# Layer 0 of a two-layer encoder: low parts on VectorE, normalisation on GpSimd, first up pair interleaved

## The chip, the cores and the metric

One Trainium2 chip, 8 cores, one program on all of them. Each core computes one window of the output: five windows of the prompt (512 tokens) and three of the sample (two sequences of 256 tokens). Time is the device time in microseconds of the slowest core, the median over several runs.

## The reference, cut to what matters

Two layers (`DEPTH = 2`), width 1024, 8 query heads on 2 key heads of 64, a convolution mixer of 512 channels, FFN of 2816 with a gate. Per layer:

```python
a = rmsnorm(h, attn_norm_g[i]); z = a @ w_in[i]
q, k, v, gb, gc, u = jnp.split(z, SPLITS, axis=-1)
q = apply_axial_rope(rmsnorm(q, q_norm_g[i]), cos, sin)      # same for k
o_attn = bidir_gqa(q, k, v)                                  # softmax(q k^T * scale) v
o_conv = gb * dwconv3(gc * u, mix_conv_w[i])
mixed = concatenate([rmsnorm(o_attn, attn_out_g[i]), rmsnorm(o_conv, conv_out_g[i])])
h = h + mixed @ w_out[i]
f = dwconv3(rmsnorm(h, ffn_norm_g[i]) @ w_up[i], ffn_conv_w[i])
g, up = jnp.split(f, 2, axis=-1)
h = h + (jax.nn.silu(g) * up) @ w_down[i]
h = h + jax.nn.sigmoid(h @ w_ple_gate[i]) * (p[i] @ w_ple_proj[i])
```

All arrays are float32.

## The kernel before, in words

Layer 0 is computed by every core for all 512 tokens (channels on the partitions, tokens along the free dimension); layer 1 only for the core's own 108 columns, except keys and values. Layer 0 reaches float32 accuracy by splitting: a value is rounded to float32r (`w_hi`, `in_hi`), the rest is kept as a second float32r value (`w_lo = raw - w_hi`), and a product is three matmuls: hi by hi, lo by hi, hi by lo (L503 to L505). Layer 1 multiplies float32 directly (L513).

The work of TensorE is a list of **jobs**. A job computes 128 output channels from 8 tiles of 128 inputs (11 for `w_down`), one **piece** per tile; in layer 0 a piece is 3 matmuls. Job number g goes to side "A" (even) or "B" (odd), use g // 2; side A accumulates in bank psA, B in psB. In layer 0: jobs 0 to 5 are keys, queries and values, 6 to 17 the mixer's inputs (q = g - 6; per mixer tile j the parts 3j, 3j+1, 3j+2), 18 to 25 the output projection, 26 on the up projection in pairs (A gate, B value; the first pair is 26, 27, the second 28, 29), later down and gate jobs. The banks are halves: most jobs use the first 512 columns, the pairs of odd i the second, and an output job both.

A weight passes through: SyncE loads `raw` (ring of 3 in layer 0; the load of job g waits for the low part of g - 3), ScalarE makes `w_hi` (`w_high`, L859; waits for job g - 3 to be done, as there are three buffers), then GpSimd (L1182) or VectorE (L1296) makes `w_lo` (`w_low`). `POOL_LOWS = 28`: GpSimd makes the low parts 1 to 27, VectorE 0 and from 28 on. Each engine calls its `w_low` at fixed places of its program; every engine runs its instructions strictly in the order written, and they meet by semaphores only. `ready(s, l, k)` is TensorE's wait ahead of a job: its low part, and that VectorE has emptied the bank's last user (`emptied`).

Stages of layer 0, in order: input norm and jobs 0 to 7 with the factors of the heads woven in (`factor_sums`, `factor_root` on ScalarE, `factor_inverse` on VectorE, `factor_turn`, `factor_high`, `factor_low`, `factor_spread`: an RMS factor is summed over partitions, turned and spread by small matmuls). Each pair of heads r = 0 to 4 is scaled (`z_scale`), turned by rotary tables (`z_sines` and `z_rope` on VectorE, `z_cosine` on GpSimd, the swap by DMA) and split (`z_high`, `z_low`). Then 16 **units** of attention, n = 0 to 15, each two tiles t of 128 queries against 512 keys. In a unit TensorE does: `scores` of unit n+1, `turn(n, 0)` (transposes probabilities into psD), a piece, `turn(n, 1)`, three pieces, `weigh(n)` (times V), a last piece. Beside it VectorE does: maxima of the next unit (`top_of`, L1605, then its scaling L1608), `pt_low` (L1622), `norm` (reciprocal L1614 and product L1617), mixer steps (`mixer_gate`, `mixer_sides` with the taps L1482 and L1486, `mixer_end`), and `o_out` (L1688). ScalarE does the exponentials (`exp`), `pt_high`, the centre tap, the copy `o_low`, `w_high`. V is transposed at (7, 3), that is in job 7 after tile 3, into psD[:, 0:512], the place of `turn(n, 0)`, so TensorE waits for V's low part before unit 0:

```python
                pe.wait_ge(v_lo.sem, v_lo.done(l, 0))
```

Then the output projection. For each job m = 0 to 7 VectorE multiplies both halves by their factors (L1724, L1728; the second empties the bank), adds both to `h` (L1731, L1734), ScalarE makes `in_hi`, VectorE `in_lo` (L1298) and the sum of squares (L1337). The first up jobs wait tile by tile for `in_lo` (job 26, `phase=1`); the sums, the turn and the spread of the FFN factor stand in job 27 after its tiles 0, 1 and 2. Each pair of up jobs is emptied, convolved (centre tap on ScalarE, side taps on VectorE, L1770 and L1774), gated by Silu, multiplied on GpSimd (L1257).

The lines that change and how they are called:

Of the kernel before, what the change touches and what calls it, by code (L numbers as in the profile page):

```python
# [27 lines left out]
P = 128  # L28
# [63 lines left out]
POOL_LOWS = 2 * AT_UP[0] + 2  # L92
# [79 lines left out]
def trunk_program(nc, x, p_all, p_win, w_in, w_out, w_up, w_down, w_gate, w_proj, vec, tables, tables_own,  # L172
                  sines_from, mats, spread_of, flags_of, valid_of, y):
    with ExitStack() as ctx:
# [30 lines left out]
        eps, warm = sb("eps", [P, 1]), sb("warm", [P, 1])  # L205
        flags = sb("flags", [P, N_FLAGS])
        top, neg_top, total, inv_total = (sb(n, [P, 4]) for n in ("top", "neg_top", "total", "inv_total"))
# [68 lines left out]
        scored, topped, neg_topped, exped = (event(n, nq) for n in ("scored", "topped", "neg_topped", "exped"))  # L276
# [211 lines left out]
        def _(pe):  # L488
# [88 lines left out]
            def turn_v(l):  # L577

                pe.wait_ge(emptied["B"].sem, emptied["B"].done(l, JOB_V[l][1]))
                for t in range(NB):  # L580
                    mm = nc.tensor.transpose(ps["D"][:, t * P:(t + 1) * P], v_rows(l)[:, t * P:(t + 1) * P], ident)
# [64 lines left out]
            for l in range(DEPTH):  # L646
# [74 lines left out]
                pe.wait_ge(v_lo.sem, v_lo.done(l, 0))  # L721
# [3 lines left out]
                for n in range(UNITS[l]):  # L725
                    if n + 1 < UNITS[l]:
                        scores(l, n + 1)
                    turn(l, n, 0)
# [5 lines left out]
                    for _ in range(PIECES[l][n] - 1 - BEFORE_WEIGH[l]):  # L734
# [50 lines left out]

                def down_pieces(f, s, k, kts, first=False):
# [49 lines left out]
        def _(act):  # L836
# [5 lines left out]
            act.wait_ge(eps_set, 1)  # L842
# [19 lines left out]
            def factor_root(l, f, bank, n, columns):  # L862
# [3 lines left out]
                if f >= 2:  # L866
                    act.wait_ge(f_inverted.sem, f_inverted.done(l, f - 2))
                nc.scalar.activation(f_root[f % 2][0:rows, 0:2 * b], ps[bank][0:rows, T:T + 2 * b], ACT.Sqrt,
                                     bias=eps[0:rows, 0:1], scale=1.0 / n).then_inc(f_rooted.sem, 1)
# [41 lines left out]
            def v_high(l):  # L911
                act.wait_ge(v_turned.sem, v_turned.done(l, 0))
                nc.scalar.copy(v_hl[:, :, :, 0:HEAD_DIM],
                               ps["D"][:, 0:T].rearrange("p (t g d) -> p t g d", g=N_KV, d=HEAD_DIM)
# [1017 lines left out]
```

## Time and profile before

| | us |
|---|---|
| median of 3 runs | 922.28 (919.69 to 923.62) |
| the profiled execution | 923.63 |
| its span, slowest core (3) | 921.8 |
| spans of the 8 cores | 913.7 to 921.8 |
| TensorE matmul busy | 869.0 (94%), 4640 instructions |
| VectorE busy | 537.3 (58%), 989 |
| ScalarE busy | 338.1 (37%), 595 |
| GpSimd busy | 149.1 (16%), 116 |

Busy times come from one profiled execution. Matmuls overlap, so a busy TensorE is not one at its peak. The granted clock of TensorE is 1.00 at 2.4 GHz and 0.50 at 1.2 GHz. "Idle before, releaser" of an instruction is the time in which its engine stood before it, and what it waited for.

### The profile page before, as it was taken

What the parts mean: (1) busy time and instruction counts of PE and PEld (TensorE: products, weight loads), DVE (VectorE), ACT (ScalarE), POOL (GpSimd) and SP (SyncE); (2) the same over time, 40 slices, a digit from 0 to 9 for tenths busy, and PEclk for the clock granted to TensorE, in tenths of its full rate; (3) what the DMA queues carried; (4) which work ended last, traced back from release to release, by engine and by line L of the source; (5) the groups of instructions that cost most, each with busy time, mean ns of one, the idle gap of its engine ahead of it and who ended that gap; (6) DMA issues with size and microseconds to landing.
All of it is one profiled execution on the core that took longest, in us unless ns stands there. A gap on an engine that the chain in (4) does not pass through costs nothing.

```text
span 921.8 us, 12280 instructions; the slowest of 8 cores (913.7 to 921.8 us)
## 1 busy us (share of the span) xinstructions
PE 869.0 (94%) x4640; PEld 728.8 (79%) x4640; DVE 537.3 (58%) x989; ACT 338.1 (37%) x595; POOL 149.1 (16%) x116
## 2 busy tenths in 40 slices
PE   4996998979989999999999999999999989999998
PEld 3775877857767888888888888887775889999998
DVE  4368889895875666653266666443356874542521
ACT  5334555662334344421144444322223362321210
POOL 2246122333420111100011111000131010100100
PEclk9798999997998999999999999999999997999999
DMA  8133011011322332333133333332118745897961
GB/s 262 64 104 113 23 47 46 24 50 43 114 69 69 102 104 92 118 114 94 64 92 92 98 108 126 114 126 69 46 69 301 227 134 168 270 345 245 322 232 39
DMA packets 31452, 113.84 MB, mean 124 GB/s; under 512 B 4986, under 2 KB 5370, under 8 KB 31138
## 3 DMA queue, kind: packets, MB, share of 16 engines
q1 hardware_dynamic: 31394, 113.07, 38.5%
q8 instruction: 37, 0.61, 0.3%
q14 instruction: 21, 0.17, 0.1%
HBM read 111.30 MB, written 0.44 MB: 121 GB/s over the span
## 4 chain that ended last, share of the span: by engine, by line
PE 74%; DVE 17%; ACT 4%; issue 3%; DMA 1%; SPq 0%; POOL 0%; DVEq 0%; ACTq 0%
PE psA L513 10%; PE psB L513 9%; PE psA L503 8%; PE psB L503 8%; PE psA L504 8%; PE psA L505 8%; PE psB L505 8%; PE psB L504 8%; DVE top L1605 2%; DVE pt_lo L1622 2%; DVE h L1731 1%; DMA h<-in_x 1%; PE psD L821 1%; PE psC L821 1%; DVE conv_out L1482 1%
## 5 line engine op out<-in xcount | busy, mean ns | idle before, releaser
L859 ACT CAST w_hi<-raw 128x1024 fp32r<-128x1024 f32 (+1 forms) x94 | 102.9, 1096 | 112.7 <-PE psA L505 64.9
L503 PE MATMUL psA<-in_hi,w_hi 128*128 128x512 f32 x280 | 116.2, 415 | 16.9 <-DVE in_lo L1298 16.7
L503 PE MATMUL psB<-in_hi,w_hi 128*128 128x512 f32 x280 | 115.7, 413 | 0.0
L504 PE MATMUL psA<-in_lo,w_hi 128*128 128x512 f32 x280 | 111.6, 398 | 0.0
L505 PE MATMUL psA<-in_hi,w_lo 128*128 128x512 f32 x280 | 111.4, 398 | 0.0
L504 PE MATMUL psB<-in_lo,w_hi 128*128 128x512 f32 x280 | 111.0, 397 | 0.0
L505 PE MATMUL psB<-in_hi,w_lo 128*128 128x512 f32 x280 | 111.0, 396 | 0.0
L1296 DVE TENSOR_TENSOR w_lo<-raw,w_hi 128x1024 fp32r<-128x1024 f32 (+1 forms) x67 | 89.1, 1330 | 6.5 <-ACT w_hi L859 6.4
L1182 POOL TENSOR_TENSOR w_lo<-raw,w_hi 128x1024 fp32r<-128x1024 f32 x27 | 67.9, 2515 | 154.3 <-ACT w_hi L859 154.3
L1120 ACT ACTIVATE mix<-mix,vc 128x512 f32<-128x512 f32 (+1 forms) x88 | 48.9, 555 | 115.1 <-DVE mix L1360 110.9
L503 PEld LDWEIGHTS psA<-in_hi,w_hi 128*128 128x128 f32 x280 | 54.2, 193 | 30.5 <-issue 13.3
L1257 POOL TENSOR_TENSOR mix<-mix 128x512 f32<-128x512 f32 x22 | 28.3, 1288 | 286.3 <-DVE mix L1774 286.3
L505 PEld LDWEIGHTS psA<-in_hi,w_lo 128*128 128x128 f32 x280 | 54.0, 193 | 11.8
L503 PEld LDWEIGHTS psB<-in_hi,w_hi 128*128 128x128 f32 x280 | 53.8, 192 | 11.8 <-issue 1.3
L505 PEld LDWEIGHTS psB<-in_hi,w_lo 128*128 128x128 f32 x280 | 53.7, 192 | 11.6
L504 PEld LDWEIGHTS psB<-in_lo,w_hi 128*128 128x128 f32 x280 | 54.0, 193 | 10.9 <-issue 1.0
L504 PEld LDWEIGHTS psA<-in_lo,w_hi 128*128 128x128 f32 x280 | 54.2, 194 | 10.5 <-issue 0.7
L513 PE MATMUL psA<-own_in,raw 128*128 128x108 f32 x480 | 60.0, 276 | 1.2 <-DVE mix_win L1362 1.2
L513 PE MATMUL psB<-own_in,raw 128*128 128x108 f32 x480 | 59.9, 275 | 0.2 <-DVE mix L1362 0.2
L1770 DVE SCALAR_TENSOR_TENSOR mix<-mix,vc 128x512 f32<-128x512 f32 (+1 forms) x88 | 47.3, 538 | 21.4 <-ACT mix L1120 21.4
L513 PEld LDWEIGHTS psA<-own_in,raw 128*128 128x128 f32 x480 | 56.8, 192 | 2.1 <-issue 1.8
L513 PEld LDWEIGHTS psB<-own_in,raw 128*128 128x128 f32 x480 | 56.6, 192 | 0.4 <-issue 0.4
(241 smaller groups left out, 1547.3 us busy)
## 6 DMA issues: line engine op xcount, KB each, us to landing
raw<-in_w_up SPq DMA_DIRECT2D x88, 512.0 KB, 3.7
raw<-in_w_down SPq DMA_DIRECT2D x32, 704.0 KB, 5.6
raw<-in_w_in SPq DMA_DIRECT2D x36, 512.0 KB, 5.0
raw<-in_w_out SPq DMA_DIRECT2D x16, 512.0 KB, 4.0
raw<-in_w_gate SPq DMA_DIRECT2D x16, 512.0 KB, 6.4
h<-in_x SPq DMA_DIRECT2D x4, 512.0 KB, 10.1
mix<-in_w_proj SPq DMA_DIRECT2D x2, 1024.0 KB, 6.8
mix<-mix SPq DMA_DIRECT2D x20, 64.0 KB, 2.0
```

What stands on the lines that cost most here:

```text
L503: nc.tensor.matmul(out, hi_w, hi, start=first, stop=False)
L504: nc.tensor.matmul(out, hi_w, lo, start=False, stop=False)
L505: return nc.tensor.matmul(out, lo_w, hi, start=False, stop=last)
L513: return nc.tensor.matmul(out[:, 0:own.shape[-1]], raw[ring_of(l, s, k)][:, kt * P:(kt + 1) * P], own, start=first, stop=last)
L821: mm = nc.tensor.matmul(ps[out][:, 0:n_own], proj_raw[:, w], (p_raw, p_own)[l][:, kt * n_own:(kt + 1) * n_own], start=kt == 0, stop=kt == ...
L859: nc.scalar.copy(w_hi[g % PARTS][:].rearrange("p k n -> p (k n)")[:, 0:n], raw[ring_of(l, s, k)][:, 0:n]).then_inc(hi_made[s].sem, 1)
L1120: nc.scalar.activation(segs(l, up_out[side][:, 0:n_own]), taps(l, up_in[side], 1), ACT.Copy, scale=vc[:, l, c:c + 1]).then_inc(up_centre[s ...
L1182: nc.gpsimd.tensor_tensor(w_lo[i][:].rearrange("p k n -> p (k n)")[:, 0:n], raw[ring_of(l, s, k)][:, 0:n], w_hi[i][:].rearrange("p k n -> ...
L1257: nc.gpsimd.tensor_tensor(up_out[1] if l == 0 else act_own[:, n, :], up_out[0][:, 0:n_own], up_out[1][:, 0:n_own], ALU.mult).then_inc(prod ...
L1296: ins = nc.vector.tensor_tensor(dst, src, hi.bitcast(F32), ALU.subtract)
L1605: nc.vector.reduce_max(top[rows, c:c + 1], ps["C"][rows, t * T:(t + 1) * T], AX_X).then_inc(topped.sem, 1)
L1770: nc.vector.scalar_tensor_tensor(out, taps(l, buf, 0), vc[:, l, c:c + 1], out, ALU.mult, ALU.add).then_inc(up_left[side].sem, 1)
```

## The change

Seven things, all in layer 0 unless said. (1) GpSimd makes the low parts 1, 2 and 20 to 28, VectorE 3 to 19 and from 29 on; where the two take turns, the one waits for the other's last low part on that side. (2) The product of the probabilities with the inverse total goes from VectorE to GpSimd, in both layers; VectorE keeps the reciprocal (`invert`). (3) The scale of the scores is put into the factor of the queries (`eps_q`), so the negated maximum is one instruction. (4) V is transposed into psB[:, 512:1024], and its low part is awaited at `weigh(0)`. (5) In unit 0 of layer 0 one piece stands ahead of `turn(0, 0)`. (6) Sines, rotation and parts of head pair 3 move behind the first maxima. (7) `first_pair` runs the up jobs 26 and 27 tile by tile in turns, and the FFN factor's steps go into job 28, after its tiles 0, 2 and 4.

```diff
-POOL_LOWS = 2 * AT_UP[0] + 2
+POOL_LOWS = [1, 2, *range(2 * (AT_OUT + 1), 2 * AT_UP[0] + 3)]
+DVE_LOWS = [g for g in range(3, JOBS) if g not in POOL_LOWS]
...
+        turned_v = ps["B"][:, 512:512 + T]
...
             def weigh(l, n):
...
+                if n == 0:
+                    pe.wait_ge(v_lo.sem, v_lo.done(l, 0))
...
-                pe.wait_ge(v_lo.sem, v_lo.done(l, 0))
...
+                    early = PIECES[l][n] - 1 - BEFORE_WEIGH[l] if n == 0 else 0
+                    for _ in range(early):
+                        next_piece()
                     turn(l, n, 0)
...
+                def first_pair():
+                    for s in "AB":
+                        ready(s, l, AT_UP[0])
+                    made = (in_lo_made, in_hi_made)[l]
+                    for kts in (range(KT - 1), (KT - 1,)):
+                        for kt in kts:
+                            pe.wait_ge(made.sem, made.done(l, (1 - l) * KT + kt))
+                            for s in "AB":
+                                mm = in_piece(s, l, AT_UP[0], kt)
+                                if kt == KT - 1:
+                                    mm.then_inc(job_done[s].sem, 1)
...
-                        first = f == 0 and i == 0
-                        in_job("A", l, AT_UP[f] + i, phase=1 if first else None)
-                        in_job("B", l, AT_UP[f] + i,
-                               between={0: ffn_sums, 1: lambda: factor_turn(l, F_FFN[l], "C", n_own),
-                                        2: lambda: factor_spread(l, F_FFN[l], "C", n_own)} if first else {})
+                        if f == 0 and i == 0:
+                            first_pair()
+                            continue
+                        in_job("A", l, AT_UP[f] + i,
+                               between={0: ffn_sums, 2: lambda: factor_turn(l, F_FFN[l], "C", n_own),
+                                        4: lambda: factor_spread(l, F_FFN[l], "C", n_own)} if f == 0 and i == 1 else {})
+                        in_job("B", l, AT_UP[f] + i)
...
         # ScalarE: z_high(3) moves behind v_high; exp with scale=1.0
...
         # GpSimd
+                def norm(n, t):
+                    c, no = 2 * (n % 2) + t, q_no(n, t)
+                    rows = slice(0, QT[l])
+                    pool.wait_ge(inverted.sem, inverted.done(l, no))
+                    a = probs[rows, n % 2, t, :]
+                    nc.gpsimd.tensor_scalar(a, a, inv_total[rows, c:c + 1], None, ALU.mult).then_inc(normed.sem, 1)
                 if l == 0:
-                    for cosines in ((), (), (0, 1), (2,), (3,), (4,), ()):
-                        w_low(l)
-                        for r in cosines:
-                            z_cosine(l, r)
+                    for r in range(5):
+                        z_cosine(l, r)
+                    for t in range(TILES):
+                        norm(0, t)
...
                 for n in range(UNITS[l]):
-                    for q in ended_before(l, n):
-                        w_low(l)
+                    if n + 1 < UNITS[l]:
+                        for t in range(TILES):
+                            norm(n + 1, t)
...
         # VectorE: w_low after the sums of the input, after the empties of jobs 0 and 1,
         # after z_factor_low(0), after z_scale(2), (3), (4), and after z_rope(3)
...
-                    nc.vector.reduce_max(top[rows, c:c + 1], ps["C"][rows, t * T:(t + 1) * T],
-                                         AX_X).then_inc(topped.sem, 1)
-                    dve.wait_ge(topped.sem, topped.done(l, no))
-                    nc.vector.tensor_scalar(neg_top[rows, c:c + 1], top[rows, c:c + 1], -SCALE, None,
-                                            ALU.mult).then_inc(neg_topped.sem, 1)
+                    nc.vector.tensor_reduce(neg_top[rows, c:c + 1], ps["C"][rows, t * T:(t + 1) * T], AX_X, ALU.max,
+                                            negate=True).then_inc(neg_topped.sem, 1)
...
                 if l == 0:
                     pads(l, [conv_in])
+                    z_sines(l, 3)
                     dve.wait_ge(padded.sem, padded.done(l, 0))
                     mixer_step(0)
-                    z_low(l, 3)
                 for t in range(TILES):
-                    norm(0, t)
+                    invert(0, t)
                 if l == 0:
                     v_low(l)
+                    z_rope(l, 3)
+                    w_low(l)
                     mixer_step(1)
...
                     if l == 0 and n == 0:
+                        z_low(l, 3)
                         z_rope(l, 4)
...
                     for q in ended_within(l, n):
                         if q % 3 == 2:
                             mixer_step(q)
+                    for q in ended_before(l, n):
+                        w_low(l)
+                    if n + 1 == UNITS[l]:
+                        w_low(l)
...
                         up_empty(f, i, 0)
                         if l == 0 and i:
                             up_low(f, i - 1)
-                        w_low(l)
+                        if f or i:
+                            w_low(l)
                         up_taps(f, i, 0)
                         up_empty(f, i, 1)
                         w_low(l)
```

`ended_before(l, n)` holds the mixer jobs q whose last piece was in unit n - 1: q = 2 for n = 2, then 3 at 4, 4 at 5, 5 at 7, 6 at 8, 7 at 10, 8 at 12, 9 at 13, 10 at 15. Piece number p (5 to a unit) belongs to job 8 + p // 8.

## Rows read from the trace of the kernel before

**Rows 1.** waits of TensorE, 20 to 300 us: total us, times, longest.

```profile
PE psD L622 <- DVE pt_lo L1622: 9.6, 7, 2.1
PE psC L597 <- DVE v_hl L1434: 7.3, 1, 7.3
PE psA L503 <- DVE in_lo L1298: 3.9, 2, 3.7
PE psA L503 <- DVE mix_lo L1298: 2.3, 1, 2.3
PE psC L552 <- DVE f_inv L1322: 2.0, 1, 2.0
PE psD L552 <- DVE f_inv L1322: 2.0, 1, 2.0
```

**Rows 2.** stretches: length, each engine's busy us (count), granted clock, DMA, GB/s.

```profile
62.60:66.00 3.40, 3.40 (x9) 2.72 (x10) 2.34 (x4) 1.76 (x4) 0.55 (x1) 0.51 0.51 96
89.50:93.30 3.80, 3.80 (x11) 3.11 (x12) 2.42 (x6) 0.59 (x1) 0.27 (x1) 0.50 0.43 138
93.30:204.90 111.60, 102.03 (x552) 83.90 (x551) 97.39 (x194) 65.91 (x135) 30.16 (x15) 0.98 0.13 39
97.60:104.04 6.44, 6.44 (x36) 5.24 (x35) 4.83 (x12) 4.45 (x10) 0.00 (x0) 1.00 0.01 3
216.00:229.60 13.60, 13.60 (x41) 10.32 (x40) 4.56 (x7) 2.64 (x5) 3.56 (x2) 0.51 0.00 0
264.00:272.80 8.80, 5.09 (x22) 3.77 (x22) 7.15 (x10) 3.43 (x5) 1.26 (x1) 1.00 0.20 60
274.20:284.50 10.30, 10.30 (x32) 7.92 (x31) 3.94 (x8) 3.56 (x6) 0.00 (x0) 0.50 0.07 10
```

**Rows 3.** timeline, VectorE: start, us, instruction, [idle before].

```profile
56.16 4.87 DVE L1427 TENSOR_TENSOR k_lo<-zcos,k_hi 64x512 fp32r<-64x512 f32 x4 [2.19 <-ACT k_hi L898]
...
86.48 2.37 DVE L1617 TENSOR_SCALAR probs<-probs,inv_total 128x512 f32<-128x512 f32 x1
...
110.45 2.37 DVE L1482 SCALAR_TENSOR_TENSOR conv_out<-conv_in,vc,conv_out 128x512 f32<-128x512 f32 x1 [0.62 <-ACT conv_out L931]
```

**Rows 4.** timeline, GpSimd.

```profile
109.87 2.40 POOL L1182 TENSOR_TENSOR w_lo<-raw,w_hi 128x1024 fp32r<-128x1024 f32 x1 [20.10 <-ACT w_hi L859]
```

**Rows 5.** groups, whole span: busy us, mean ns; last row ns min/median/max.

```profile
L1296 DVE TENSOR_TENSOR w_lo<-raw,w_hi 128x1024 fp32r<-128x1024 f32 x51 | 63.2, 1239 | 3.3 <-ACT w_hi L859 3.3
...
L1617 DVE TENSOR_SCALAR probs<-probs,inv_total 128x512 f32<-128x512 f32 x32 | 22.4, 701 | 1.1
...
L1688 DVE TENSOR_TENSOR mix<-psD,o_low 64x256 f32<-64x256 f32 x16 | 6.6, 415 | 4.7 <-ACT o_low L1078 4.5
...
L1257 POOL TENSOR_TENSOR mix<-mix 128x512 f32<-128x512 f32 x22 | 28.3, 1288 | 286.3 <-DVE mix L1774 286.3
...
L1239 POOL MEMSET sum_c<- 128x512 f32 x1 | 0.5, 519 | 0.0
...
L1617 DVE TENSOR_SCALAR probs<-probs,inv_total x40: 485/488/2617, 85.2 to 752.2; 128x512 f32<-128x512 f32 x32, 108x512 f32<-108x512 f32 x8
```

**Rows 6.** timeline, TensorE, `weigh(0)`.

```profile
95.95 0.28 PE L622 MATMUL psD<-pt_hi,v_hl 128*128 128x256 f32 x1
```

**Rows 7.** timeline, VectorE, last output job.

```profile
268.59 0.68 DVE L1724 TENSOR_TENSOR conv_out<-psB,mix 128x512 f32<-128x512 f32 x1
269.19 0.68 DVE L1728 TENSOR_TENSOR conv_in<-psB,mix 128x512 f32<-128x512 f32 x1
...
271.98 0.75 DVE L1298 SCALAR_TENSOR_TENSOR in_lo<-h,vc,in_hi 128x512 fp32r<-128x512 f32 x1 [0.79 <-ACT in_hi L1108]
```

**Rows 8.** timeline, TensorE, starts of up jobs 28 and 30.

```profile
285.61 0.39 PE L503 MATMUL psA<-in_hi,w_hi 128*128 128x512 f32 x1
...
296.49 0.39 PE L503 MATMUL psA<-in_hi,w_hi 128*128 128x512 f32 x1
```

**Rows 9.** timeline, ScalarE, copy of the FFN factor.

```profile
280.06 0.58 ACT L881 COPY r_in<-psC 128x512 f32<-128x512 f32 x1 [2.07 <-PE psC L558]
```

More of the change, by code:

```diff
@@ L205, in trunk_program @@
         eps, warm = sb("eps", [P, 1]), sb("warm", [P, 1])
+        eps_q = sb("eps_q", [P, 1])
         flags = sb("flags", [P, N_FLAGS])
-        top, neg_top, total, inv_total = (sb(n, [P, 4]) for n in ("top", "neg_top", "total", "inv_total"))
+        neg_top, total, inv_total = (sb(n, [P, 4]) for n in ("neg_top", "total", "inv_total"))
         h_own, own_in = sb("h_own", [P, KT, W_OWN]), sb("own_in", [P, KT, W_OWN])
@@ L733, in _ @@
                     weigh(l, n)
-                    for _ in range(PIECES[l][n] - 1 - BEFORE_WEIGH[l]):
+                    for _ in range(PIECES[l][n] - 1 - BEFORE_WEIGH[l] - early):
                         next_piece()
@@ L980, in _ @@
                     nc.scalar.activation(warm[:], eps[:], ACT.Exp)
-                    z_high(l, 3)
                     w_high(l)
@@ L1045, in _ @@
                     v_high(l)
+                if l == 0:
+                    z_high(l, 3)
                 w_high(l)
@@ L1167, in _ @@
         def _(pool):
-            for e in (*lo_made.values(), summed, z_cos, product, h_next[0], in_sum[1]):
+            for e in (*lo_made.values(), summed, z_cos, normed, product, h_next[0], in_sum[1]):
                 e.open(pool)
             nc.gpsimd.memset(eps[:], EPS).then_inc(eps_set, 1)
-            ahead = [0]
+            nc.gpsimd.memset(eps_q[:], EPS / SCALE ** 2).then_inc(eps_set, 1)
+            lows = iter(POOL_LOWS)
             def w_low(l):
-                g = ahead[0]
-                if l or g == POOL_LOWS:
+                if l:
                     return
-                ahead[0] += 1
+                g = next(lows)
                 (s, k), n, i = slot_of(g), weight_tiles_of(g) * P, g % PARTS
+                if g > 2 and g - 2 not in POOL_LOWS:
+                    pool.wait_ge(lo_made[s].sem, lo_made[s].done(l, k - 1))
                 pool.wait_ge(hi_made[s].sem, hi_made[s].done(l, k))
@@ L1204, in _ @@
                 if l == 0:
-                    ahead[0] += 1
                     w_low(l)
@@ L1235, in _ @@
                 for n in range(UNITS[l]):
-                    for q in ended_before(l, n):
-                        w_low(l)
+                    if n + 1 < UNITS[l]:
+                        for t in range(TILES):
+                            norm(n + 1, t)
                     if n == 0:
@@ L1248, in _ @@
                 add_square(7, sum_c)
-                for m in range(8):
+                for g in POOL_LOWS[3:]:
                     w_low(l)
@@ L1301, in _ @@
             in_made, mix_made = (in_hi_made, in_lo_made), (mix_hi_made, mix_lo_made)
-            ahead = [POOL_LOWS]
+            lows = iter(DVE_LOWS)
             def w_low(l):
-                g = ahead[0]
-                if l or g == JOBS:
+                if l:
                     return
-                ahead[0] += 1
+                g = next(lows, None)
+                if g is None:
+                    return
                 (s, k), n, i = slot_of(g), weight_tiles_of(g) * P, g % PARTS
-                if g < POOL_LOWS + 2:
+                if g - 2 not in DVE_LOWS:
                     dve.wait_ge(lo_made[s].sem, lo_made[s].done(l, k - 1))
@@ L1552, in _ @@
                         z_scale(l, r)
-                    z_sines(l, 3)
-                    z_rope(l, 3)
+                        w_low(l)
                 else:
@@ L1699, in _ @@
                             mixer_step(q)
+                    for q in ended_before(l, n):
+                        w_low(l)
+                    if n + 1 == UNITS[l]:
+                        w_low(l)
                 for n in range(TILES, N_OUT_FIRST):
@@ L1787, in _ @@
                             up_low(f, i - 1)
-                        w_low(l)
+                        if f or i:
+                            w_low(l)
                         up_taps(f, i, 0)
```

30 lines of the change are left out of this document (15 added, 15 removed).

## The prediction

> **What bounds the kernel now.** I read the span and the granted clock first, then the waits of TensorE in layer 0, then the stretches by clock, then the timelines. TensorE is busy nearly everywhere; what can be won is where it stands still, and the half clock that follows. Between 20 and 300 us the six largest waits come to some 27 us, and VectorE releases every one [rows 1]. Three are long for one instruction: 7.3 us for V's low part, 3.7 for the last low part of the first up input, and seven waits of `weigh` for `pt_lo`, 9.6 together. After such a stop the clock is granted at half (1.2 instead of 2.4 GHz): 3.8 us after the V wait, 13.6 after the two waits around 205 to 215, 10.3 after the wait at 269 [rows 2]. At half clock a stretch loses half its length, so these cost 1.9, 6.8 and 5.2 us more.
>
> Why VectorE is late: instructions with two SBUF inputs stand still while GpSimd computes a low part. The mixer's left tap starts at 110.45 and takes 2.37 us, where an undisturbed instruction of its kind and size, `in_lo` at 271.98, takes 0.75; four `k_lo` take 4.87, one normalisation 2.37 against a median of 0.488 [rows 3, 5, 7]. GpSimd's `w_lo` runs 109.87 to 112.27, and the blocked tap ends just after it [rows 4]. The Trainium skill, "SBUF — State Buffer", section "Who interferes with whom", has it so: the first to start holds the shared ports for its whole instruction. That speaks against this change at one point: GpSimd's new normalisation reads SBUF too.
>
> **Part 1, low parts and normalisation.** VectorE gains 17 low parts (jobs 3 to 19) at 1.24 us, 21.1 us; GpSimd does 11 instead of 27. VectorE loses 32 normalisations in layer 0 (median 0.488, 15.6 us) and the scaling of each maximum. So VectorE's own work hardly falls; the blocks of 1.2 to 2.1 us go, and smaller ones come. GpSimd's normalisation of 128x512 is not in the trace. Lower bound: its 128x512 memset, 0.52 us; upper: its two-input 128x512 product, 1.29 [rows 5]. I take 0.85, between, as one input is read rather than two. By the Trainium skill, "GPSIMD Engine Reference", "Elementwise — side-by-side cycle accounting", one-input work is bound at 1.03 cycles an element, an estimate of 0.45 us plus dispatch; the total would then be about 1 us better.
>
> *Projections (20 to 82 us).* The seven low parts placed here mostly fall into VectorE's waits. Only the one after `z_scale(2)` matters: `k_lo` shrinks from 4.87 to about 2.8, the low part adds 1.2, so the inverse that TensorE awaits (2.0 us of wait) is 0.8 earlier. A wait of 1.2 instead of 2.0 probably keeps the full clock, saving half of 3.4 us [rows 1, 2], 1.7. The first scores then wait about 0.5 for the fourth scaling. Net -2.0.
>
> *Start of attention.* V turned in its own bank and awaited only at `weigh` takes away the 7.3 us wait. What is late next is VectorE on its way to `pt_lo`: two maxima, sines 3, one mixer, two inverts, V low, rope 3, low part 9, mixer with gate, two maxima and two `pt_lo`, 12 long instructions at about 0.7 plus 1.2, with some 1.5 of GpSimd blocks. Laid end to end from the second maximum (about 76.9) they end near 87.5. So `weigh(0)` starts near 87.5 instead of 95.95 [rows 6], 8.4 earlier including the 2.0 above. Then some is given back: `z_low(3)`, `z_rope(4)` and `z_high(4)` now stand between `weigh(0)` and `weigh(1)`, and the norms block them: about 2. One stop of 1.8 before `weigh(3)` goes, with its slow clock: -1. At `weigh(4)` I have -7.5 in all.
>
> *The later units.* A unit takes TensorE 6.44 us [rows 2]. VectorE was busy 97.4 us in 93.3 to 204.9, or 6.1 for each of 16 units, and unevenly. Normalisations with their blocks leave (22.4 us in layer 0 [rows 5]), some 8 us of blocks on taps and pads leave, ten low parts (12.4) come, and blocks by norms come (at most 32 of 0.85 would be 27; I take a third, 9, since maxima and `pt_lo` read PSUM): 88 us, 5.5 for each of the 16 units, under the 6.44. So the remaining 7.9 us of waits for `pt_lo` (9.6 less 1.8) fall to about 0.8: -7.1. But a new wait comes. VectorE issues `w_low(g)` after `o_out(n)`, hence after `weigh(n)`; behind it on VectorE stand the next maxima. Job 11's first piece follows `weigh(4)` directly: the copy and the addition of the output (0.42 [rows 5], the copy estimated alike), then 1.24 with hand-overs, makes 2.2 us. Job 16 stands so behind `weigh(12)`, with the mixer's sides ahead: 2.9. Job 13: 0.9. That is +6.0, and one fall of the clock +1.7. The other seven have a spare 0 to 2 us. Bounds of these waits: 0 (TensorE late anyway) and 13 (two more jobs late, each wait with a clock fall). Net of the later units +0.6; attention in all -6.9.
>
> *Output projection.* Low parts 18 and 19 (2.5 us) stand before `mix_lo`, against one 2 us block that goes: the 2.3 us wait becomes one for `w_lo(18)`. The factor wait (2.0) shrinks to about 1.4, and the half clock of 13.6 us may not come. If it does not, the addition chain starts 4.7 earlier; its cadence is VectorE's, with GpSimd still in it. Ends 0 and -5.2; I take -2.5.
>
> **Part 2, the first up pair.** Before, A runs from 264.0 up to its last tile, stands 3.7, and ends the pair with B at 285.61 [rows 1, 2, 8]. After, TensorE waits for both banks ahead of the first piece. B's bank is emptied by the product that starts at 269.19 [rows 7], so it stands from 263.9 to about 269.9: 6 us instead of 3.7. The last `in_lo` (271.98 [rows 7], about 1.3 later since GpSimd now makes low part 28 then) is no longer awaited. The next pair runs undisturbed from 285.61 to 296.49 [rows 8], so 16 pieces take 10.9; with about 2.2 of half clock the pair ends at 283.0, 2.6 earlier. Then the cost: the FFN sums, turn and spread stand in job 28, behind 11 us of products that had no need to wait for them. `r_in`, copied at 280.06 [rows 9], is copied near 288.2. Only then do VectorE's first empty and, after ScalarE's tap, two taps and the second empty run, and behind them low part 29, done at about 294.3; its high part is queued behind the same tap. TensorE ends job 28 at 290.2 and stands 4.1 us, then 1.7 for the clock. Job 29 ends near 301.5 against 296.49 [rows 8]: **+5.0**. Bounds: +3 (no clock fall) and +8 (jobs 30 and 31 late too). Later pairs have room in VectorE.
>
> **Part 3, layer 1.** Eight normalisations leave VectorE, which paces its attention: -1, bounds -3 and +1 (one more hand-over before each turn). Scale folded into the query factor, one-instruction negated maximum, a second epsilon: nothing beyond that, GpSimd's memset is ahead of all work.
>
> **Sum.** -6.9 - 2.5 + 5.0 - 1.0 = -5.4. The profiled execution took 923.6 (span 921.8); 918.2 for it. It lies 1.3 above the median of 922.28, so the forecast is **917** us.
>
> **Rivals.** (1) *Low parts late on VectorE, slower.* Place: the units where `w_low` follows `o_out`. For: VectorE is strictly in order and GpSimd had these parts ready ahead. Against: only three of ten jobs have no spare time. If two more are late by 1.5 and all five waits bring a half clock, the waits cost 6 + 3 + 8.5 = 17.5 instead of 7.7, so 917 + 9.8, about 927. It decides against the kernel from some 13 us on. (2) *The two cancel.* The half clock in the output projection stays (+2.5) and the up pair costs 7 (+2): 921.5. For: the waits there only shrink. (3) *The start is worth more.* The output projection keeps its clock (-2.5), and the up stage costs 1.5 to 2 as TensorE reaches it with more slack: 911. Against: its chain follows from the order of instructions. (4) *The early V release does nothing*: `weigh` would stand for `pt_lo` until 94; 923. For: VectorE is the releaser either way; against: the blocks removed.
>
> **How the numbers follow.** Forecast 0.38, rival 1 0.22, rival 2 0.20, rival 3 0.15, rival 4 0.05. The forecast alone spans 913 to 921. The range 908 to 928 takes in rivals 1 to 3. Outside plus or minus 0.5% (917.7, 926.9; less cannot be told from no change): faster 0.3 of the forecast case and all of rival 3, 0.45; slower from rival 1 and tails, 0.18; the same 0.37.
>
> **What would show it.** Right: no wait for `v_hl`; `weigh(0)` near 87.5; a wait of TensorE for VectorE's `w_lo` behind `weigh(4)` and `weigh(12)`; about 6 us of wait at 264 less the shift, released by the product into `conv_in`; a wait of 4 us for `w_lo` at job 29. Wrong: GpSimd's normalisation over 1.3 us, `pt_lo` waits still near 9 us, or no wait at job 29.

## The result and the profile after

The changed kernel takes 928.17 us (median of 16 runs, beside 921.73 for the kernel before in the same set). The ratio is 1.0057, with a 95% interval from 1.0043 to 1.0072: 5.3 us slower. The forecast was 917.0 us, faster. The profiled execution took 927.12 us.

The cores' spans lie between 916.8 and 925.3 us. Core 6 is the slowest and the one read below (span, mean granted clock):

```profile
core 6: 925.3 us, clock 0.972
```

The first section of the profile's page, one line. Against the kernel before, VectorE (DVE) lost 26 us of work and GpSimd (POOL) gained 26, as the change means it; TensorE (PE) is no better off:

```profile
PE 867.3 (94%) x4640; PEld 726.8 (79%) x4640; DVE 511.2 (55%) x925; ACT 336.1 (36%) x595; POOL 175.5 (19%) x141
```

The waits of TensorE, 20 to 300 us, total, times, longest. This list answers [rows 1]:

```profile
PE psB L507 <- DVE w_lo L1332: 8.5, 4, 3.7
PE psA L507 <- DVE conv_in L1767: 7.4, 3, 6.3
PE psA L507 <- DVE w_lo L1332: 6.5, 3, 3.6
PE psA L507 <- DVE mix_lo L1334: 3.0, 2, 1.8
PE psD L628 <- DVE pt_lo L1654: 1.7, 2, 1.5
PE psC L549 <- DVE sum_h L1485: 1.7, 1, 1.7
PE psD L556 <- DVE f_inv L1358: 1.0, 1, 1.0
```

V's 7.3 us and eight of the 9.6 us for `pt_lo` are gone. In their place stand 15.0 us for VectorE's low parts (`w_lo`), of which nothing was there before, and 6.3 us for one emptied bank. From TensorE's timeline: start, duration, instruction, and in brackets the idle time ahead of it with its releaser. The first row answers [rows 6], the next four are jobs 11, 13, 16 and 18, the last two the first up pair and job 29:

```profile
84.88 0.39 PE L628 MATMUL psD<-pt_hi,v_hl 128*128 128x256 f32 x1 [0.28 <-DVE pt_lo L1654]
...
115.76 0.50 PE L507 MATMUL psB<-in_hi,w_hi 128*128 128x512 f32 x1 [2.04 <-DVE w_lo L1332]
...
140.17 0.50 PE L507 MATMUL psB<-in_hi,w_hi 128*128 128x512 f32 x1 [1.83 <-DVE w_lo L1332]
...
176.13 0.80 PE L507 MATMUL psA<-in_hi,w_hi 128*128 128x512 f32 x1 [3.64 <-DVE w_lo L1332]
...
200.56 0.50 PE L507 MATMUL psA<-mix_hi,w_hi 128*128 128x512 f32 x1 [2.17 <-DVE w_lo L1332]
...
262.97 0.77 PE L507 MATMUL psA<-in_hi,w_hi 128*128 128x512 f32 x1 [6.31 <-DVE conv_in L1767]
...
287.18 0.50 PE L507 MATMUL psB<-in_hi,w_hi 128*128 128x512 f32 x1 [3.73 <-DVE w_lo L1332]
```

**The account by stages.** The start of a core and the clock differ by some us from core to core, so one core of each trace is a poor account. I took from TensorE's timeline of all eight cores the first product, the first and last `weigh` of each layer, the first output product and the up pairs, and the median of each difference (us):

| stage | before | after | change | forecast |
|---|---|---|---|---|
| first product to `weigh(0)` | 83.3 | 69.7 | -13.7 | -8.4 |
| `weigh(0)` to `weigh(4)` | 27.4 | 27.7 | +0.4 | +0.9 |
| `weigh(4)` to `weigh(15)` | 77.9 | 83.9 | +6.0 | +0.6 |
| `weigh(15)` to the end of the output projection | 57.2 | 59.7 | +2.5 | -2.5 |
| from there to the third up pair | 33.9 | 38.1 | +4.2 | +5.0 |
| from there to layer 1's `weigh(0)` | 443.9 | 445.1 | +1.1 | 0 |
| layer 1, `weigh(0)` to `weigh(3)` | 15.2 | 21.2 | +6.0 | -1.0 |
| from there to the end | 166.0 | 164.8 | -1.2 | 0 |

These add to +5.3 against the forecast's -5.4; medians of stages need not add up to a span, and the median core's grew by 4.1. Attention of layer 0 came out near the forecast, -7.3 for -6.9, though by two errors of 5 us that nearly cancel. The sign was lost in two other terms: layer 1, off by 7, and the output projection, off by 5.

The ratios are taken over the executions with an undisturbed clock alone and the medians over all, and as e1 to e4 and g1 to g4 below met chips on which the kernel before itself took 952.9 and 962.1 us, mostly by cores 0 to 3, their totals are held against these two and decide nothing alone, and their stages are medians of cores 4 to 7.

**Layer 1.** Three engines between `weigh(1)` and `weigh(2)`, after:

```profile
744.48 3.11 POOL L1243 TENSOR_SCALAR probs<-probs,inv_total 108x512 f32<-108x512 f32 x2 [2.05 <-DVE inv_total L1649]
747.55 0.42 POOL L1267 TENSOR_TENSOR sum_h<-sum_h,sq 128x108 f32<-128x108 f32 x1
...
748.06 0.29 ACT L910 ACTIVATE sq<-mix_win 128x108 f32<-128x108 f32 x1 [3.02 <-POOL sum_h L1267]
748.38 0.34 ACT L1103 COPY o_low<-psD 64x216 f32<-64x216 f32 x1
...
748.75 0.54 DVE L1728 TENSOR_TENSOR mix_win<-psD,o_low 64x108 f32<-64x108 f32 x2 [3.69 <-ACT o_low L1103]
...
752.85 0.37 PE L628 MATMUL psD<-pt_hi,v_hl 128*128 128x216 f32 x1 [1.55 <-DVE pt_lo L1654]
```

GpSimd works 3.11 us on two normalisations; its addition of a square stands behind them; ScalarE's next square waits 3.02 for that addition, with the copy of `o_low` queued behind; VectorE waits 3.69 for the copy, with the next maxima behind. At the end TensorE waits: it stands 4.2 us between `weigh(0)` and `weigh(3)` of this layer on core 6, where it stood 1.1 before. The size of the piece is in the groups (busy us, mean ns, then idle):

```profile
L1243 POOL TENSOR_SCALAR probs<-probs,inv_total 128x512 f32<-128x512 f32 x32 | 53.3, 1676 | 55.7 <-DVE inv_total L1649 55.7
...
L1243 POOL TENSOR_SCALAR probs<-probs,inv_total 108x512 f32<-108x512 f32 x8 | 12.4, 1566 | 18.3 <-DVE inv_total L1649 18.3
```

1.57 to 1.68 us, where VectorE took 0.49 [rows 5]. My upper bound of 1.29, the two-input product of the same size, was too low.

### The profile page after: what moved, and what is told of

It reads as the page before. It is cut to its first block, busy times and chain, and to the rows that moved or that the text cites. A ratio compares the mean times of both kernels' runs of the same rounds, so it can differ in the third digit from the quotient of the medians.

```text
span 925.3 us, 12244 instructions; the slowest of 8 cores (916.8 to 925.3 us)
## 1 busy us (share of the span) xinstructions
PE 867.3 (94%) x4640; PEld 726.8 (79%) x4640; DVE 511.2 (55%) x925; ACT 336.1 (36%) x595; POOL 175.5 (19%) x141
## 4 chain that ended last, share of the span: by engine, by line
PE 75%; DVE 14%; ACT 5%; issue 3%; POOL 1%; DMA 1%; SPq 0%; DVEq 0%; ACTq 0%
PE psA L517 9%; PE psB L517 9%; PE psA L507 9%; PE psB L507 8%; PE psB L509 8%; PE psB L508 8%; PE psA L509 8%; PE psA L508 8%; DVE w_lo L1332 2%; DVE h L1770 1%; POOL probs L1243 1%; DMA h<-in_x 1%; ACT probs L1042 1%; PE psD L844 1%; PE psC L844 1%
## 5 line engine op out<-in xcount | busy, mean ns | idle before, releaser
L1332 DVE TENSOR_TENSOR w_lo<-raw,w_hi 128x1024 fp32r<-128x1024 f32 (+1 forms) x83 | 109.4, 1319 | 6.5 <-ACT w_hi L882 6.1
L1243 POOL TENSOR_SCALAR probs<-probs,inv_total 128x512 f32<-128x512 f32 (+1 forms) x40 | 65.7, 1654 | 73.9 <-DVE inv_total L1649 73.9
L517 PE MATMUL psA<-own_in,raw 128*128 128x108 f32 x480 | 61.9, 277 | 2.7 <-DVE mix_win L1398 2.0
L517 PE MATMUL psB<-own_in,raw 128*128 128x108 f32 x480 | 62.1, 280 | 0.2 <-DVE mix L1398 0.2
L517 PEld LDWEIGHTS psB<-own_in,raw 128*128 128x128 f32 x480 | 58.6, 197 | 0.4 <-issue 0.3
```

What stands on the lines that cost most here:

```text
L517: return nc.tensor.matmul(out[:, 0:own.shape[-1]], raw[ring_of(l, s, k)][:, kt * P:(kt + 1) * P], own, start=first, stop=last)
L1243: nc.gpsimd.tensor_scalar(a, a, inv_total[rows, c:c + 1], None, ALU.mult).then_inc(normed.sem, 1)
L1332: ins = nc.vector.tensor_tensor(dst, src, hi.bitcast(F32), ALU.subtract)
```

## The experiments

Stage times below are medians over the cores as above.

### Layer 1's normalisations back on VectorE (e1, f1)

```diff
 def norm(n, t):                     # GpSimd
+    if l == 1:
+        return
...
 def invert(n, t):                   # VectorE, after the reciprocal
+    if l == 1:
+        dve.wait_ge(inverted.sem, inverted.done(l, no))
+        nc.vector.tensor_scalar(a, a, inv_total[rows, c:c + 1], None, ALU.mult).then_inc(normed.sem, 1)
```

> The changed kernel, but in layer 1 the eight products of the probabilities with the inverse total are on VectorE again (layer 0 keeps them on GpSimd). Theory 1: layer 1's attention lost about 6 us because GpSimd takes 1.6 us for one product, and its sums of squares stand behind two of them; so this run is 5 to 7 us under the changed kernel (about 921, ratio to before 0.998 to 1.002), and layer 1's attention takes as long as before. Rival: the two clock phases differ by chance; then at most 2 us less.

Measured: 951.0 us beside 952.9. From the first to the last of layer 1's four weighs it is 14.6 us. The same edit on another chip:

> The kernel after (928.2) with layer 1's eight normalisations back on VectorE; all else stays. Theory (on GpSimd the normalisation takes 1.6 us instead of 0.49, and two of them stand ahead of the squares and their sum that the next inverse needs): the four weighs of layer 1 lie 14.6 us apart from first to last instead of 21.2 (as e1_norm_l1_dve had it), so 928.2 - 6.5 = 921.7, the same as before within 0.5%. Rival (layer 1's loss comes from the state in which TensorE reaches it, the clock above all, and is made up again in the rest of the layer): the span of the four weighs shrinks, but the time stays above 926.

Measured: 920.5 us beside 923.7, ratio 0.9953 (0.9923 to 0.9984), against the full change's 1.0057. The weighs span 14.6 us on every core, 0.6 less than before, so the other edits had a little to win here. The two ratios differ by 9.6 us and the stage by 6.6. Of the other 3, which are within the intervals, 2.3 lie in layer 0's units, where the two kernels are the same (109.4 for 111.7; the clock, see below). In the trace of f1 the same place reads:

```profile
738.17 0.49 DVE L1655 TENSOR_SCALAR probs<-probs,inv_total 108x512 f32<-108x512 f32 x1
...
738.77 0.56 DVE L1655 TENSOR_SCALAR probs<-probs,inv_total 108x512 f32<-108x512 f32 x1
...
739.14 0.29 ACT L910 ACTIVATE sq<-mix_win 128x108 f32<-128x108 f32 x1 [0.59 <-POOL sum_h L1269]
...
739.83 0.54 DVE L1734 TENSOR_TENSOR mix_win<-psD,o_low 64x108 f32<-64x108 f32 x2 [0.50 <-ACT o_low L1103]
```

ScalarE waits 0.59 for the sum and VectorE 0.50 for `o_low`, instead of 3.02 and 3.69. The loss in the stage is theirs. Around it two small differences cancel: `weigh(0)` of layer 1 comes 1.6 us sooner after the third up pair (443.4 instead of 445.1), and from the last `weigh` to the end it is 1.6 longer (166.4 instead of 164.8).

### Is it the place in the queue, or the duration? (f2)

```diff
 for n in range(UNITS[l]):           # GpSimd
-    if n + 1 < UNITS[l]:
+    if l == 0 and n + 1 < UNITS[l]:
         for t in range(TILES): norm(n + 1, t)
     ... add_square(...)
+    if l and n + 1 < UNITS[l]:
+        for t in range(TILES): norm(n + 1, t)
```

> The kernel after with one order changed on GpSimd: in layer 1's units it adds the squares first and then normalises the next unit's probabilities (after: the other way round). Theory (the place in the queue is what costs, ScalarE's o_low copy and VectorE's o_out standing behind GpSimd's sum): most of the 6.5 us of layer 1 come back, the four weighs lie 16 to 17 us apart, and the time is near 924. Rival (the duration of 1.6 us is what costs, wherever it stands, as TensorE's weigh then waits for the probabilities instead): 20 us or more apart, and 927 to 930.

Measured: 925.0 us beside 923.7, ratio 1.0002 (0.9971 to 1.0032). The weighs of layer 1 span 21.9 us, more than the 21.2 of the kernel after. So in this stage my theory fell and the rival held. The time as a whole came out lower than the rival's 927, with 161.5 us from the last `weigh` to the end instead of 164.8; but single cores of f3, which has the order of after, show anything from 161.3 to 167.1 there, so I don't put that to the order. From the trace of f2, core 2:

```profile
745.69 3.17 POOL L1243 TENSOR_SCALAR probs<-probs,inv_total 108x512 f32<-108x512 f32 x2
...
745.61 0.54 DVE L1731 TENSOR_TENSOR mix_win<-psD,o_low 64x108 f32<-64x108 f32 x2 [1.27 <-ACT o_low L1103]
...
747.31 0.59 PE L612 MATMUL psD<-mat,probs 108*128 108x108 f32 x4 [1.23 <-POOL probs L1243]
748.92 0.59 PE L612 MATMUL psA<-mat,probs 108*128 108x108 f32 x4 [0.80 <-POOL probs L1243]
...
754.57 0.93 PE L612 MATMUL psD<-mat,probs 108*128 108x108 f32 x4 [2.15 <-POOL probs L1243]
```

The queue behind `o_low` is indeed gone (VectorE waits 1.27, not 3.69), but the normalisations now start later and TensorE waits for them itself, 1.23, 0.80 and 2.15 us. A unit of layer 1 took 4.0 to 6.2 us before; 3.1 us of GpSimd lie on its cycle in either order.

### All normalisations back on VectorE (e2)

As e1, with `l in (0, 1)`.

> The changed kernel with all 40 products on VectorE again, in both layers; all other parts of the change stay. Theory 1: GpSimd's product (1.6 us, holding up two-input instructions of VectorE) also costs in layer 0: 2 to 4 us less than with layer 1 alone restored, about 918. Rival: in layer 0 the products are hidden behind TensorE, and VectorE, with 10 low parts more, is the bound; then equal to or up to 3 us slower than with layer 1 alone restored.

Measured: 949.5 us beside 952.9. `weigh(0)` to `weigh(15)` takes 107.1 us, against 111.7 after, layer 1 14.6. So with the low parts on VectorE, GpSimd's normalisations cost 4.6 us in layer 0's units as well, part of it by the clock: it is 0.95 to 0.98 there in e2 and 0.94 on most cores after. The total shows less of it, as `weigh(0)` comes 73.4 us after the first product, 1.9 later than in e1.

### The first up pair as before (e3, f3)

The pair's A pieces and then its B pieces, the FFN factor's steps between the B pieces, and low part 28 on VectorE, as in the lines with a minus of the change.

> The changed kernel with the first up pair as before: job 26, then job 27 with the FFN factor's steps in it, and low part 28 on VectorE after its first empty. Both theories: the wait of 6.3 us for the emptied bank becomes one of 3.7 for the last low part, the wait of 3.7 for low part 29 goes; 4 to 6 us less than the changed kernel, about 923 (ratio 1.000 to 1.002). If the pair is worth less than 2 us the step of my sum that cost it at +5.0 was right only by chance of the clock.

Measured: 951.9 us beside 952.9; it is within the spread of that chip and tells little. Again, on the other chip:

> The kernel after with the first up pair as before: A's pieces and then B's, the FFN factor's sums and turn between B's pieces, and the pair's low part on VectorE where it was. Theory (the interleaved pair pushes the FFN factor, the first emptying and low part 29 back, and costs the 5.0 us that the two traces show): 928.2 - 5.0 = 923.2, no wait of 3.7 us for w_lo at job 29. Rival (the 5 us are only moved, the up stage being held by VectorE's emptying anyway): 926 to 929, with the waits turning up at jobs 29 to 31.

Measured: 922.7 us beside 923.7, ratio 0.9967 (0.9937 to 0.9997). From the end of the output projection to the third up pair the eight cores take 33.1 us in the median, 38.1 in the kernel after: the 5 us are real and stay won; the two ratios to the kernel before differ by 8, each known to some 3 us or less. In f3, core 6, the one stop left in this stretch is that of before, and no wait for `w_lo` follows:

```profile
260.11 0.50 PE L507 MATMUL psA<-in_hi,w_hi 128*128 128x512 f32 x1 [3.69 <-DVE in_lo L1332]
```

### The low parts back on GpSimd (e4)

Parts 3 to 19 in their old places of GpSimd's queue, behind the two normalisations of a unit; all else as after.

```diff
-POOL_LOWS = [1, 2, *range(2 * (AT_OUT + 1), 2 * AT_UP[0] + 3)]
+POOL_LOWS = [*range(1, 2 * AT_UP[0] + 3)]
...
     if n + 1 < UNITS[l]:            # GpSimd
         for t in range(TILES): norm(n + 1, t)
+    for q in ended_before(l, n):
+        w_low(l)
```

> The changed kernel with the low parts 3 to 19 on GpSimd at their old places, behind the products of the same unit (GpSimd keeps the products). Theory 1 (low parts late on VectorE cost TensorE some 8 to 11 us in units 4, 7, 12 and at the output projection): those waits go, but GpSimd then does two products (3.1 us) and a low part (2.4) in a row, and blocks VectorE; I expect a net loss of 0 to 5 us against the changed kernel. Rival: the move of the low parts is itself the mistake; then 5 us or more faster than the changed kernel.

Measured: 944.9 us beside 952.9, the lowest of e1 to e4. The rival held. `weigh(0)` to `weigh(15)` takes 96.9 us (96.7 to 97.0 on all eight cores), 14.8 less than after and 9 less than before; `weigh(0)` comes 74.9 us after the first product instead of 69.7. So what I took for the heart of the change, the low parts moving to VectorE, wins 5 us ahead of the attention and loses 15 in it, some 10 at full clock, where the waits for `w_lo` are 9.1, and 5 by the clock behind them (read in the part on the later units).

### The gains alone (f4)

f1, f3 and e4 in one kernel.

> Low parts 3 to 19 back on GpSimd, layer 1's normalisations back on VectorE, and the first up pair as before; what stays of the change is the early release of V's bank with its low part awaited only at weigh, the new order ahead of the attention, one-instruction maxima, and GpSimd's normalisation in layer 0. Theory (the three parts' prices add: 14.8 us for the low parts, read from e4_lows_on_gpsimd between weigh(0) and weigh(15), 6.5 for layer 1, 5.0 for the up pair): 928.2 - 26.3 = 902. Rival (the 14.8 are given back in part, since e4's output projection then has GpSimd's low parts in VectorE's way again, and its first weigh is up to 5 us later): 908 to 914. A further rival, that the start's gain itself disappears without the low parts on VectorE: weigh(0) back near 95 and 917.

Measured: **901.03 us** (899.88 to 902.73) beside 923.7, ratio 0.9733 (0.9684 to 0.9783). It beats both kernels. The sum of the prices gave 902. That it fits so well is partly luck: the start gives back 4.5 us (`weigh(0)` 74.2 us after the first product), which the sum had left out, and the output projection wins 2.5, which it had left out as well. The sum started from the kernel after on another chip, too: by the ratios (1.0057 and 0.9733) the three parts are worth 30 us, not 27. `weigh(0)` to `weigh(15)` takes 96.75 us on all eight cores, 6.45 for each of 15 intervals, which is the 6.44 that an unhindered unit took before [rows 2]. TensorE's waits in that stretch, 84 to 196 us, are nearly empty:

```profile
PE psD L628 <- DVE pt_lo L1660: 3.6, 2, 2.1
PE psA L507 <- DVE mix_lo L1340: 2.3, 1, 2.3
PE psA L612 <- POOL probs L1243: 1.0, 4, 0.4
PE psD L612 <- POOL probs L1243: 0.8, 1, 0.8
```

### Which part carries the gain (g1, g2)

g1 is the kernel before with layer 0's `norm` on GpSimd and nothing else; g2 is f4 with all normalisations on VectorE, so with the early release of V.

> The kernel before, with one part of the change alone: layer 0's 32 normalisations on GpSimd (VectorE still takes the inverses; low parts, V, up pair and layer 1 stay as before). Theory (it is these normalisations leaving VectorE that shortened the units in f4_gains_alone, 96.8 us from weigh(0) to weigh(15) instead of 106.0): the same 97 to 98 here, weigh(0) still 83 us after the first product, and 921.7 - 9 = 912.7. Rival (the units got shorter in f4 because VectorE came out of the early V release with a lead, not through the normalisations): 104 or more for the units, and 920 to 923.

Measured: 949.1 us beside 962.1. The units take 100.7 us (97.8 to 101.5), between theory and rival: these normalisations alone give 5 of the 9 us that f4 wins there. And `weigh(0)` comes 75.3 us after the first product, not 83, which neither theory had. TensorE's timeline of g1 shows where it comes from:

```profile
80.46 0.50 PE L597 MATMUL psC<-k_hi,q_st 128*128 128x512 f32 x1 [2.83 <-DVE v_hl L1450]
...
91.19 0.66 PE L608 MATMUL psD<-mat,probs 128*128 128x128 f32 x4 [2.68 <-POOL probs L1219]
```

V's low part is awaited 2.83 instead of 7.38 us: on VectorE the two first normalisations stood ahead of it, the second blocked for 2.37 us [rows 3].

> f4_gains_alone with layer 0's normalisations on VectorE as well, so that of the change only the early V release, the order ahead of the attention and the one-instruction maximum are left. Theory: first product to weigh(0) stays at 74 us (83.3 before), the units go back to 104 to 106 us with their waits for pt_lo, and the time is 901 + 9 = 910. Rival (normalising on GpSimd gains nothing where VectorE has room): the units stay at 97 and the time at 901 to 903.

Measured: 951.1 us beside 962.1. Start 74.8 us, units 103.6: the theory held, within half a us of its lower end. The waits for `pt_lo` are back, 84 to 190 us of g2's core 6:

```profile
PE psD L628 <- DVE pt_lo L1660: 10.0, 8, 2.2
```

So each of the two alone frees 8 us at the start, and both together no more than 9 (f4, 74.2), as if they cleared the same queue, VectorE's ahead of the first `weigh`. In the units the two moves don't add either (us from `weigh(0)` to `weigh(15)`, all with the early release of V):

| | low parts on GpSimd | low parts on VectorE |
|---|---|---|
| normalisations on VectorE | 103.6 (g2) | 107.1 (e2) |
| normalisations on GpSimd | 96.8 (f4) | 111.7 (after) |

Moving the normalisations wins 7 where the low parts stay, and loses 5 where they move. The loss of 5 is not in TensorE's waits, which come to 10.6 to 12.3 us in the units of e2 and 11.2 to 12.0 after. Part of it is how often the clock falls. On core 1 of e2 and core 0 of the kernel after, each with one short stretch of half clock, the units take 106.4 and 108.4 us, so 2 us stay whose cause is open.

### The low parts split (g3)

f4 with parts 3 to 8 alone on VectorE, in the places of the change.

> f4_gains_alone with low parts 3 to 8 alone on VectorE, in the places ahead of the attention that the change gives them; 9 to 27 are GpSimd's. Theory (VectorE has waits there that hold them, and GpSimd's parts no longer stop it: after took 69.7 us from the first product to weigh(0), f4 74.2): 70 us, units still 96.8, and 901 - 4.5 = 896.5. Rival (VectorE's backlog is only moved into the first units): weigh(0) at 70 but the units at 100 to 101, and 900 to 902.

Measured: 939.0 us beside 962.1, a ratio of medians of 0.976, the lowest of g1 to g4; f4 had 0.973 on the other chip, so the two can't be ranked. `weigh(0)` comes at 72.1 us, where g2 and e4, with all low parts on GpSimd, had 74.8 and 74.9: 2.7 of the 4.5 us, so the theory's 70 was not reached. The units take 97.1: the rival, a backlog moved into them, is out.

### The place of the low parts in VectorE's queue (g4)

```diff
+    for q in ended_before(l, n):
+        w_low(l)
     dve.wait_ge(o_low_out.sem, o_low_out.done(l, n))
     ... o_out ...
-    for q in ended_before(l, n):
-        w_low(l)
```

> The kernel after, with the ten low parts of the units in another place of VectorE's queue: ahead of the wait for o_low (so ahead of o_out) instead of behind it. Theory (they are late because o_out waits for weigh, not because VectorE lacks time): the waits of TensorE for w_lo between 100 and 200 us, 11.3 us in after, fall to under 3, the units take 102 to 104 us instead of 111.7, and the time is 928.2 - 8.5, about 919.5. Rival (VectorE is short of time in the units whatever the order): waits for pt_lo or for the conversion's banks take their place, the units take 109 or more, and the time is 925 to 930.

Measured: 959.7 us beside 962.1, the units 105.7 us. It lies between the two: 6 of the 15 us come back, and TensorE still waits 4.9 us for `w_lo`, not under 3. In the output projection it gives back 1.7 (68.1 us from `weigh(15)` to the first up product, after 66.4). In TensorE's waits, 90 to 190 us:

```profile
PE psA L507 <- DVE w_lo L1332: 3.3, 1, 3.3
PE psD L628 <- DVE pt_lo L1654: 2.0, 2, 1.4
PE psB L507 <- DVE w_lo L1332: 1.6, 2, 1.3
PE psD L612 <- POOL probs L1243: 1.4, 2, 0.7
```

The one long wait, job 16's, was not behind `o_out` but behind the mixer. VectorE in the kernel after:

```profile
173.03 0.80 DVE L1518 SCALAR_TENSOR_TENSOR conv_out<-conv_in,vc,conv_out 128x512 f32<-128x512 f32 x1 [1.39 <-ACT conv_out L955]
173.87 0.75 DVE L1522 SCALAR_TENSOR_TENSOR conv_out<-conv_in,vc,conv_out 128x512 f32<-128x512 f32 x1
174.54 0.41 DVE L1723 TENSOR_TENSOR mix<-psD,o_low 64x256 f32<-64x256 f32 x1
174.87 1.20 DVE L1332 TENSOR_TENSOR w_lo<-raw,w_hi 128x1024 fp32r<-128x1024 f32 x1
```

VectorE has time (it stands idle 1.39 us here, and a further 2.60 right behind the low part), but the low part waits its turn behind instructions that wait for ScalarE, which had itself waited for TensorE's turned probabilities (1.68 and 0.55 us, for psD and psA, from 166.7 us on). GpSimd had no such queue ahead of it.

## Why the prediction was wrong

**Layer 1 (-1, measured +6.0): the first step that failed.** "Eight normalisations leave VectorE, which paces its attention: -1, bounds -3 and +1 (one more hand-over before each turn)." I priced the relief of VectorE and one hand-over, but not the duration of the new instruction in the cycle of a unit, nor what is queued behind it on GpSimd. With my own 0.85 us a pair would have lain 1.7 us on a cycle, with the measured 1.57 it is 3.1. f1 gives the term its price, 6.6 us in the stage; f2 shows that a better order would not have saved it.

**GpSimd's normalisation (0.85 us, measured 1.57 to 1.68).** I took the two-input product's 1.29 for a ceiling, "as one input is read rather than two". The instruction with one tensor and a scalar for each partition is slower than the one with two tensors: mean 1676 ns for 128x512. The Trainium skill, "GPSIMD Engine Reference", "Elementwise — side-by-side cycle accounting", from which I worked out an estimate of 0.45 us plus dispatch, was further off still; the measurement decides. The prediction's own mark for being wrong, "GpSimd's normalisation over 1.3 us", came true.

**Output projection (-2.5, measured +2.5): the second that failed.** One half was foreseen, the wait for `w_lo(18)` (2.17 us). Two things were not. First, behind it come two more waits, 1.15 and 1.80 us, since VectorE's `mix_lo` is blocked there by GpSimd. The rows are VectorE's, then GpSimd's:

```profile
201.56 5.20 DVE L1334 SCALAR_TENSOR_TENSOR mix_lo<-mix,vc,mix_hi 128x512 fp32r<-128x512 f32 x3
...
200.76 2.01 POOL L1267 TENSOR_TENSOR sum_h<-sum_h,sq 128x512 f32<-128x512 f32 x1 [5.56 <-ACT sq L910]
202.74 2.80 POOL L1209 TENSOR_TENSOR w_lo<-raw,w_hi 128x1024 fp32r<-128x1024 f32 x1
```

Second, the half clock that I hoped to save from 216 to 229.6 us [rows 2] was that of core 3. Here is core 1 of the kernel before in the same stretch, behind the same two waits of 2.3 and 2.0 us (columns: length, busy time of TensorE, its weight loads, VectorE, ScalarE, GpSimd, then clock):

```profile
216.00:229.60 13.60, 13.15 (x63) 10.18 (x63) 8.10 (x11) 4.84 (x8) 5.04 (x3) 1.00 0.12 39
```

Clock 1.00. The output products took 60 us on cores 0, 3 and 6 and 55.5 on the other five; after, they take 55.7. What looked like a gain of up to 5.2 exists on three cores of eight in that execution (4.5 us there), its three slowest.

**Start of attention (-8.4, measured -13.7): right in kind, too small.** No wait for `v_hl`, as said, and `weigh(0)` at 84.88 instead of the named 87.5 (core 6; 81.0 in the median of the cores). g2 prices the early release, together with the new order ahead of the attention and the one-instruction maxima, at 8.5 us. The low parts on VectorE, with GpSimd out of its way, are worth 4.5 (f4 to after), 2.7 of them by the parts 3 to 8 (g3); I had 2.0.

**Later units (+0.6, measured +6.0): the mechanism right, two sizes wrong.** The waits for `pt_lo` fell as said, and waits for `w_lo` came at jobs 11, 13 and 16: 2.0, 1.8 and 3.6 for 2.2, 0.9 and 2.9, with 0.9 at job 15 and 0.7 at job 10 that I had not, so 9.1 us for my 6.0. The other term is the clock. I had one fall, +1.7. On core 6 it fell behind each of the three long waits: 0.57, 0.57 and 0.50 in the 4 us from 32, 56 and 92 us after `weigh(0)`. What that costs is seen in f1, whose units are those of the kernel after. Cores 3 and 1 have the same 9.1 us of waits for `w_lo`. The rows run from `weigh(0)` to `weigh(15)`, with columns as above:

```profile
81.31:188.12 106.81, 94.93 (x518) 77.85 (x519) 74.65 (x139) 60.95 (x128) 58.78 (x37) 1.00 0.13 40
81.94:193.63 111.69, 100.61 (x518) 82.37 (x519) 74.76 (x139) 61.00 (x128) 58.17 (x37) 0.94 0.12 39
```

At clock 1.00 the stretch takes 106.8 us, with three falls 111.7: 4.9 us, or 1.6 each. The price of a fall was right, their number wasn't. The kernel before takes 104.1 where its clock is 1.00 (core 2) and 106.0 in the median. So of the 5.7 us between 106.0 and 111.7, 2.7 remain at full clock, and 3 are falls.

**First up pair (+5.0, measured 4.2 in the medians, 5.0 in f3): right.** The waits are those named: the 6 us at the emptied bank (6.31) and the 4 us at job 29 (3.73), released by the engines named.

**The rivals.** Rival 1 gave 927, next to the result, by 9 us of waits for low parts in the units and five falls of the clock, 17.5 us together. Waits of 9.1 and three falls (4.9) came, 14.0, so in the units it had the mechanism, and nearer than my 7.7. That its time came true as well is luck: it had neither the loss in layer 1 nor the one in the output projection, and the start won 5.3 more than it said. None of my cases had a loss in layer 1. Rival 4 is out: `weigh(0)` starts at 84.88 in the kernel after, not 94. The range ended at 928, just short.

## What to carry to other kernels

An instruction that moves to an idle engine takes its new duration into every cycle that it lies on: price it against the length of the cycle in each stage, the short one above all (here 6.4 us in layer 0 and 4.0 to 6.2 in layer 1), not against the engine's idle share. Work that is early on an engine with little else to do (GpSimd's low parts) becomes late when it joins an in-order queue whose instructions wait for others, even where that queue has idle time. And before a fall of the clock is priced, the same stretch is read on every core: the same waits brought none on one core and three on another.

A change of several edits is best taken apart even when it looks coherent: here three of its parts cost 27 us (928.2 to 901.0; 30 by the ratios), and what was left is worth some 23 against the kernel before.

## What the hardware showed

GpSimd's product of 128x512 with a scalar of each partition takes 1.56 us where nothing disturbs it, against 1.29 for its product of two tensors [rows 5].

Its interference with VectorE is of another kind too. In the kernel after, GpSimd's rows, then VectorE's:

```profile
77.25 3.90 POOL L1243 TENSOR_SCALAR probs<-probs,inv_total 128x512 f32<-128x512 f32 x2 [1.44 <-DVE inv_total L1649]
81.12 1.29 POOL L1253 TENSOR_TENSOR mix<-mix,cos_sin 128x512 f32<-128x512 f32 x1
...
78.50 1.22 DVE L1332 TENSOR_TENSOR w_lo<-raw,w_hi 128x1024 fp32r<-128x1024 f32 x1
...
81.15 1.75 DVE L1386 TENSOR_SCALAR conv_in<-conv_in,flags 128x2 f32<-128x2 f32 x1
```

A low part on VectorE (two inputs of SBUF) takes 1.22 us, as elsewhere [rows 5], in the middle of two normalisations of GpSimd, while these stretch from 3.11 to 3.90. Beside GpSimd's product of two tensors, even a tiny VectorE instruction takes 1.75 us, where the same one takes 0.23 at 198.57 us. The Trainium skill, "SBUF — State Buffer", section "Who interferes with whom", has a VectorE instruction with two SBUF inputs contend with a GpSimd instruction that reads SBUF; GpSimd's two-tensor work agrees (the three `mix_lo` in 5.20 us above), the normalisation did not block the low part here and got slower itself. Nor is there room for my 9 us of blocks by normalisations: from 84.9 to 196.5 us VectorE was busy 74.7 us, where I had 88.
